# Router products by groups of four row tiles, and top lists without their last replacement

**Profile.** The page is one execution under the profiler, slowest core; times in us unless marked ns, Lnnn a source line. Parts: engine busy times, 40 slices in busy tenths (PEclk is TensorE's granted clock), DMA queues, the critical chain, the costliest instruction groups (busy, mean ns, idle before and its releaser), DMA issues.

```text
span 2496.9 us, 45219 instructions
## 1 busy us (share of the span) xinstructions
PE 2434.8 (98%) x18365; PEld 1915.9 (77%) x18365; DVE 1614.9 (65%) x1342; ACT 1354.5 (54%) x1253; POOL 266.7 (11%) x233
## 2 busy tenths in 40 slices
PE   7999999599999999999999999999999999999996
PEld 6988888577777777777777777777777777777775
DVE  5443538776767675767575757575767676767665
ACT  6322333365656565656565656565656565555555
POOL 0020033102020101020101010202010102020201
PEclk9999999699999999999999999999999999999998
DMA  6002243468787878787878787878787878787877
GB/s 203 26 26 68 80 150 110 173 236 295 283 297 281 299 278 303 275 306 272 308 270 312 266 314 264 316 262 318 260 321 259 321 261 319 260 321 261 318 287 283
DMA packets 295968, 628.14 MB, mean 252 GB/s; under 512 B 21360, under 2 KB 72688, under 8 KB 295536
## 3 DMA queue, kind: packets, MB, share of 16 engines
q1 hardware_dynamic: 284160, 587.87, 64.0%
q0 software_dynamic: 11632, 37.51, 5.0%
HBM read 599.10 MB, written 26.21 MB: 250 GB/s over the span
## 4 chain that ended last, share of the span: by engine, by line
PE 82%; DMA 2%; issue 2%; DVE 1%; ACT 1%; POOL 0%; POOLq 0%; SPq 0%; DVEq 0%; ACTq 0%
PE ps L381 21%; PE ps L382 20%; PE ps L383 20%; PE ps L1565 12%; PE ps L1573 6%; PE ps L1583 2%; PE ps L1464 1%; DMA raw<-in_w_gate_dram 1%; PE ps L1522 1%; DMA raw<-in_w_down_dram 1%; PE ps L1592 0%; PE ps L1456 0%; DMA xgs<-xn_dram,qidxT 0%; DVE spl_l L1217 0%; ACT spl_h L821 0%
## 5 line engine op out<-in xcount | busy, mean ns | idle before, releaser
L1217 DVE TENSOR_TENSOR spl_l<-raw,spl_h 128x2048 fp32r<-128x2048 f32 x528 | 1209.3, 2292 | 549.6 <-ACT spl_h L821 546.8
L821 ACT ACTIVATE spl_h<-raw 128x2048 fp32r<-128x2048 f32 x528 | 1011.9, 1917 | 588.4 <-PE ps L383 381.9
L381 PE MATMUL ps<-spl_h,xT 128*128 128x512 f32 x1408 | 554.4, 394 | 0.6 <-DVE spl_l L1217 0.6
L382 PE MATMUL ps<-spl_l,xT 128*128 128x512 f32 x1408 | 549.0, 390 | 0.0
L383 PE MATMUL ps<-spl_h,xT 128*128 128x512 f32 x1408 | 548.2, 389 | 0.0
L381 PEld LDWEIGHTS ps<-spl_h,xT 128*128 128x128 f32 x1408 | 264.4, 188 | 75.3 <-issue 19.4
L1565 PE MATMUL ps<-raw,xTs 128*32 128x256 f32 (+1 forms) x6144 | 314.6, 362 | 0.0
L383 PEld LDWEIGHTS ps<-spl_h,xT 128*128 128x128 f32 x1408 | 264.4, 188 | 56.0
L382 PEld LDWEIGHTS ps<-spl_l,xT 128*128 128x128 f32 x1408 | 264.5, 188 | 53.2
L381 PE MATMUL ps<-spl_h,g 128*128 128x512 f32 x704 | 278.3, 395 | 2.5 <-DVE spl_l L1217 2.5
L382 PE MATMUL ps<-spl_l,g 128*128 128x512 f32 x704 | 274.5, 390 | 0.0
(11 more groups left out here) (234 smaller groups left out, 2012.3 us busy)
## 6 DMA issues: line engine op xcount, KB each, us to landing
raw<-in_w_up_dram SPq DMA_DIRECT2D x352, 512.0 KB, 6.7
raw<-in_w_gate_dram SPq DMA_DIRECT2D x352, 512.0 KB, 8.3
raw<-in_w_down_dram SPq DMA_DIRECT2D x176, 1024.0 KB, 13.6
win_raw<-in_w_in_dram SPq DMA_DIRECT2D x16, 512.0 KB, 3.8
xt<-in_x_dram SPq DMA_DIRECT2D x10, 512.0 KB, 10.1
xr<-in_x_dram SPq DMA_DIRECT2D x10, 512.0 KB, 4.2
acc_dram<-xr SPq DMA_DIRECT2D x10, 512.0 KB, 2.7
xn_dram<-xn SPq DMA_DIRECT2D x10, 512.0 KB, 2.9
```

Of the source, the lines that this page charges most:

```text
L381: eng.matmul(o, a_h, b_h, start=first, stop=False, skip_group_check=True)
L382: eng.matmul(o, a_h, b_l, start=False, stop=False, skip_group_check=True)
L821: act.activation(spl_h[:, i % SPL, :], raw[:, slot_of(i), :], ACT.Copy).then_inc(sh_ok, 1)
L1217: dve.tensor_tensor(spl_l[:, i % SPL, :], raw[:, slot_of(i), :], spl_h[:, i % SPL, :].bitcast(F32), ALU.subtract).then_inc(sl_ok, 1)
```

**Timings so far.**

| | us |
|---|---|
| median of 3 runs | 2497.01 (2496.97 to 2498.56) |
| the profiled execution, its time | 2498.72 |
| the profiled execution, its span | 2496.9 |
| TensorE matmul busy | 2434.8 (98%) |
| VectorE busy | 1614.9 (65%) |
| ScalarE busy | 1354.5 (54%) |
| router products (L1464), first and last start | 323.3 and 449.6 |
| all turns of the lists (L1514 to L1516) start | 469.65 |
| first expert product starts | 484.78 |
| 20 idle turns at 438.30, ahead of the last tile's turn | 2.35 |
| 24 idle turns at 479.80, ahead of the first expert | 5.33 |
| wait of L1514 (turn of the lists) for VectorE | 15.3 |

**Reference program.**

```python
def expert_choice_moe(h, w_router, w_gate, w_up, w_down):
    xt = h.reshape(t, d)                                   # d = 1024
    logits = einsum("td,de->te", xt, w_router)             # 16 experts
    aff = softmax(logits, axis=-1)
    cap = 2 * t // 16                                      # 128 prompt rows, 32 sample rows
    gates, idx = top_k(aff.T, cap)
    xe = take(xt, idx, axis=0)
    ye = einsum("ecf,efd->ecd", silu(xe @ w_gate) * (xe @ w_up), w_down) * gates
    out = zeros_like(xt).at[idx].add(ye)

x = x + y_mix @ w_out
x = x + expert_choice_moe(rmsnorm(x, norm_ffn), ...)
```

**Modification.** The normed and turned rows of four tiles are kept in four buffers. The router weights, padded with zeros from 16 to 32 columns, become the stationary side, in one of four column groups for each tile; the turned rows, 128 columns, become the moving side. One group's logits arrive turned, 32 rows for a tile; ScalarE copies them out of PSUM, TensorE transposes them back, and VectorE copies them for softmax once a group. The squares of the row norm are written to the place of the normed rows, where they had a buffer of their own. GpSimd clears the padding once. The sixteenth round of each list leaves out its replacement.

```diff
-        xnT = at("xnT", 64 * KB, [P, KD, P])
+        xnT = [at(f"xnT{n}", o * KB, [P, KD, P]) for n, o in enumerate((64, 72, 16, 24))]
-        sq2 = at("sq2", 72 * KB, [P, D])
+        lgT = at("lgT", 79 * KB, [P, P])
-        wr = at("wr", 77 * KB + 896, [P, KD, E])
+        wr = at("wr", 78 * KB, [P, KD, CAPS])
...
@@ gpsimd
+            pool.wait_ge(u_done, PROJ + 1)
+            pool.memset(wr[:, :, E:CAPS], 0.0).then_inc(wr_ok, 1)
...
@@ scalar
+            def group_logits(n):
+                act.wait_ge(lg_ps, n + 1)
+                act.activation(lgT[:, :], bank(6)[:, 0:P], ACT.Copy).then_inc(lgT_ok, 1)
...
             def rows(t, s):
                 if t + 1 < TILES:
                     stage_hi(t + 1, 1 - s)
-                if t < TILES:
+                ends = [n for n in range(3) if t == GROUPS[n][1]]
+                if t < TILES and not ends:
                     part(t)
                 if t >= 1:
                     act.wait_ge(nT_ps, t + 2)
-                    act.wait_ge(lg_ps, t)
-                    act.activation(xnT[:, :, :], bank(4, 2).rearrange("p (k t) -> p k t", k=KD), ACT.Copy).then_inc(nT_ok, 1)
-                for n in range(2):
-                    if t == GROUPS[n][1]:
-                        group_exp(n)
-                        group_rows(n)
+                    if t > 4:
+                        act.wait_ge(lg_ps, (t - 1) // 4)
+                    act.activation(xnT[(t - 1) % 4][:, :, :], bank(4, 2).rearrange("p (k t) -> p k t", k=KD),
+                                   ACT.Copy).then_inc(nT_ok, 1)
+                if t < TILES and ends:
+                    part(t)
+                for n in ends:
+                    group_logits(n)
+                    group_exp(n)
+                    group_rows(n)
                 if t < TILES:
                     act.wait_ge(x2_ok, t + 2)
-                    act.activation(sq2[:, :], xr[:, s, :], ACT.Square, accum_out=ss[:, 2 + s:3 + s]).then_inc(ss_ok, 1)
+                    act.wait_ge(xn_out[s], 16 * (t // 2 + 1))
+                    act.activation(xn[:, s, :], xr[:, s, :], ACT.Square, accum_out=ss[:, 2 + s:3 + s]).then_inc(ss_ok, 1)
...
@@ vector
-                    dve.wait_ge(top_ok[h], 3 * r + 2)
-                    dve.match_replace(A[0:n, :], v[0:n, rs], A[0:n, :], -2.0).then_inc(top_ok[h], 1)
+                    if r < CAP // 8 - 1:
+                        dve.wait_ge(top_ok[h], 3 * r + 2)
+                        dve.match_replace(A[0:n, :], v[0:n, rs], A[0:n, :], -2.0).then_inc(top_ok[h], 1)
...
-            def logits(t):
-                dve.wait_ge(lg_ps, t + 2)
-                dve.tensor_copy(aff[:, 0, t:t + 1, :], bank(6)[:, 0:E]).then_inc(lg_ok, 1)
+            def group_logits(n):
+                a, b = GROUPS[n]
+                dve.wait_ge(lt_ps, n + 1)
+                dve.tensor_copy(aff[:, 0, a:b, :], bank(6)[:, P:2 * P].rearrange("p (q e) -> p q e", q=QS)[:, 0:b - a, 0:E]).then_inc(lg_ok, 1)
+                dve.wait_ge(lg_ok, n + 1)
...
             top(1, 6, 3)
-            logits(9)
-            dve.wait_ge(lg_ok, TILES)
+            group_logits(2)
             group_shift(2)
...
@@ tensor
-            def router(t):
-                pe.wait_ge(nT_ok, t + 1)
-                if t:
-                    pe.wait_ge(lg_ok, t)
+            def router(n):
+                a, b = GROUPS[n]
+                pe.wait_ge(wr_ok, 1)
+                pe.wait_ge(nT_ok, b)
+                if n:
+                    pe.wait_ge(lg_ok, n)
                 for k in range(KD):
-                    last = pe.matmul(bank(6)[:, 0:E], xnT[:, k, :], wr[:, k, :], start=(k == 0), stop=(k == KD - 1))
+                    for t in range(a, b):
+                        q = t - a
+                        last = pe.matmul(bank(6)[q * CAPS:(q + 1) * CAPS, 0:P], wr[:, k, :], xnT[t % 4][:, k, :],
+                                         start=k == 0, stop=k == KD - 1, skip_group_check=True)
                 last.then_inc(lg_ps, 1)
+
+            def logits_turned(n):
+                pe.wait_ge(lgT_ok, n + 1)
+                pe.transpose(bank(6)[:, P:2 * P], lgT[:, :], ident[:, :]).then_inc(lt_ps, 1)
...
-                half(t, s, 1, of_done, (lambda: router(t - 1)) if t else None)
-                for n in range(2):
-                    if t == GROUPS[n][1]:
-                        group_turned(n)
+                ends = [n for n in range(2) if t == GROUPS[n][1]]
+                half(t, s, 1, of_done, {1: lambda: router(ends[0]), 2: lambda: logits_turned(ends[0])} if ends else {})
+                for n in ends:
+                    group_turned(n)
...
             rows_turned(TILES - 1)
-            router(TILES - 1)
+            router(2)
+            logits_turned(2)
             group_turned(2)
```

More of the change, by code:

```diff
@@ L290, in build @@
         nT_ok = sem("nT_ok")
+        wr_ok = sem("wr_ok")
         lg_ps = sem("lg_ps")
+        lgT_ok = sem("lgT_ok")
+        lt_ps = sem("lt_ps")
         lg_ok = sem("lg_ok")
@@ L444, in _ @@
             sp.dma_start(gffn[:, :], norm_ffn.partition_broadcast(P)[:, 0, :]).then_inc(gffn_in, 16)
-            sp.dma_start(wr[:, :, :], w_router[0].rearrange("(k p) e -> p k e", p=P)).then_inc(gffn_in, 16)
+            sp.dma_start(wr[:, :, 0:E], w_router[0].rearrange("(k p) e -> p k e", p=P)).then_inc(gffn_in, 16)
             for s in range(2):
@@ L494, in _ @@
         def _(pool):
-            for s, n in ((of_done, 2), (x1_ok, 1), (x2_ok, 1), (xn_ok, 2), (nT_ps, 2), (lg_ps, 1),
+            for s, n in ((of_done, 2), (x1_ok, 1), (x2_ok, 1), (xn_ok, 2), (nT_ps, 2),
                          (acc_out[0], 16), (acc_out[1], 16), (xn_out[0], 16), (xn_out[1], 16),
@@ L811, in _ @@
                 rows(t, t % 2)
-            group_exp(2)
-            group_rows(2)
             def split_hi(e, i):
@@ L1132, in rows @@
                     top(*mid)
-                logits(t - 1)
                 for n in range(2):
                     if t == GROUPS[n][1]:
-                        dve.wait_ge(lg_ok, t)
+                        group_logits(n)
                         group_shift(n)
@@ L1175, in _ @@
             top(0, 15, 1)
-            dve.wait_ge(top_ok[0], CAP // 8 * 3)
+            dve.wait_ge(top_ok[0], CAP // 8 * 3 - 1)
             dve.tensor_scalar(i0f[:, :], i0[:, :], -float(HALF), None, ALU.add).then_inc(cast_ok, 1)
@@ L1186, in _ @@
             top(1, 10, 6)
-            dve.wait_ge(top_ok[1], CAP // 8 * 3)
+            dve.wait_ge(top_ok[1], CAP // 8 * 3 - 1)
             dve.wait_ge(pad_rt, 1 + QS)
@@ L1439, in _, with half @@
                     project(n, 512, T)
-            def half(t, s, h, done, between=None):
+            def half(t, s, h, done, between=()):
                 wh, wl = ((woc_h, woc_l), (wof_h, wof_l))[h]
                 for k in range(JH):
-                    if k == JH // 2 and between is not None:
-                        between()
+                    if k in between:
+                        between[k]()
                     for n in range(2):
@@ L1454, in rows_turned @@
                 pe.wait_ge(xn_ok, t + 3)
+                if t:
+                    pe.wait_ge(nT_ok, t)
                 for k in range(KD):
```

**Outcome.** Run time stayed within half a per cent, down by 0.32%.

The changed kernel takes 2488.72 us, the median of 6 runs (2487.65 to 2489.78), against 2496.99 us (2494.61 to 2498.56, 6 runs) before: a ratio of 0.9968, 95% interval 0.9957 to 0.9978, or 8.3 us less, with 5.5 to 10.7 us inside the interval.

The account below looks back on a forecast made before the run. TensorE was taken to bound the row tiles, then VectorE once TensorE was freed. 5.5 + 0.8 - 0.3 us and a few small logit copies made about 6.4 us saved: 2490.6 us, range 2487.0 to 2494.5.

Parts of the forecast that it names:

- TensorE sets the pace of these tiles: Row tiles ahead of the experts: TensorE sets the pace, a router product costing it 1.69 us in a 13.62 us period.
- Tiles 1 to 4: Row tiles 1 to 4: four times 1.8 us less 2.5 us for a group with its transpose, 4.7 us gained.
- TensorE would then wait for VectorE at tiles 5 to 7: Tiles 5 to 7: VectorE needs 40.3 us against three periods of 40.9 us, so about 0.6 us is gained.
- Tile 8: Row tile 8: a group of 2.5 us in place of 1.8 us, minus 0.7 us.
- some slack regained: At tile 8: unsized slack regained beside the minus 0.7 us, giving about 5.5 us by the second group's transposes.
- the last replacement: VectorE's 16 rounds from tile 8 to the lists: the chain only loses its last replacement, 0.77 us.
- the third group's detour: VectorE's chain to the lists: the third group's detour over ScalarE and a transpose may cost 0.3 us.
- The small logit copies: A few small logit copies saved, counted without a size of their own in the sum of about 6.4 us.
- The way to the other side: Ahead of the lists TensorE idles longer, its clock returns later; first expert runs some 15 us at half rate: 2499 us.

**Why the prediction was right, and which terms were off.**

The prediction gave 2490.6 us, 6.4 us faster, with a range of 2487.0 to 2494.5; 2488.72 us was measured.

The main cause of the gain is that four router products now pass TensorE at the same time. The eight products of one tile took 1.69 us before; the 32 products of a group of four tiles, each in its own column group, take 1.88 us. With the router stationary but each tile's products done alone, one tile took 1.86 to 1.88 us again, the second row sum of tile 8 started at 425.8 us, and nothing was left of the gain in the row tiles. With the groups kept but the rows stationary the kernel took 2511.66 us. So neither turning the product round nor collecting four tiles brings anything alone; the other parts of the change (the place of the squares, the cleared padding, the lists without their last replacement) were in both of these kernels too, and neither was faster than the kernel before. This is the case of the Trainium skill, "TensorEngine Tiling (Array Packing)", "When to Use Tiling": for a streaming side of 32 columns it lists swapping it with the stationary side and tiling the columns by four. The trace agrees for this side of 16 columns, padded to 32 (1.88 us for four tiles, 1.86 to 1.88 us for one).

Point by point:

- That TensorE sets the pace of these tiles before: right. The search of the first list shortened to half its columns, in the kernel before, changed nothing beyond the noise (2497.15 us, ratio 0.9998), and the second row sum of tile 8 came 0.5 us earlier, 0.4 us of which was there at tile 1.
- Tiles 1 to 4, forecast 4.7 us: the second row sum of tile 4 came 5.4 us earlier (369.02 to 363.65), of which 0.2 us was there at the start of the tiles. A group was put at 2.5 us; with its transpose and the gaps around it, it cost 0.4 us more than a single tile's 1.8 us: the span from the turn of tile 3's rows to that sum went from 8.32 to 8.74 us.
- That TensorE would then wait for VectorE at tiles 5 to 7: right. It waits 1.8 and 1.6 us for the normed rows of tiles 5 and 7, and with the shortened search in the changed kernel both waits vanish and the time falls to 2485.95 us. The size was off: the forecast had 40.3 us for VectorE's three tiles and a gain of 0.6 us. VectorE took 39.2 us (from the normed rows of tile 4 at 368.03 to those of tile 7 at 407.20), 13.8 us for a tile with five rounds rather than 14.2, and the gain from the turn of tile 4's rows to that of tile 7's was 2.0 us (41.2 to 39.2).
- Tile 8, a loss of 0.7 us: measured 0.6 us (8.29 to 8.93 us from the turn of tile 7's rows to the second row sum of tile 8). There the gain stands at 6.8 us, where the forecast had about 5.5. Its three terms make 4.6 us (4.7, 0.6 and -0.7); the other 0.9 us, "some slack regained", was not worked out, and no run shows it as a term of its own. What was measured instead is the three terms at 5.2, 2.0 and -0.6 us, and 0.2 us from before these tiles.
- From there to the lists, the last replacement 0.8 us less and the third group's detour 0.3 us more: the step that failed in size. The stretch is 45.3 us before and 45.4 us after. The replacement is worth 0.6 us where it is left out alone (44.7 us), but in the changed kernel VectorE stands still for 0.69 us until the third group's logits have been through ScalarE and the transpose. The two cancel. The detour alone does not make this wait: with the router stationary but each tile done alone, the detour is the same, the copy of the last logits starts without a wait, and the stretch is 44.7 us. There TensorE had waited 2.9 us for the last tile's rows and turned them in 1.09 us; in the changed kernel it had waited 5.0 us (3.2 us before the change), the granted clock was at 0.62 in the first microsecond of the turn and at 0.50 behind it, and the turn took 1.77 us. That the longer idle time brings the wait is what these rows suggest; no run changed it alone.
- The small logit copies, about 0.4 us of the sum: nothing of it shows. From the second row sum of tile 8 to the normed rows of tile 9, a stretch in which one such copy falls away, it is 18.18 us in both kernels.
- The way to the other side, TensorE idle for longer ahead of the lists and a clock that comes back later for the first expert: the first half came about, ahead of the last tile (5.0 us in place of 3.2), the second did not. From the turn of the lists to the first expert product it is 13.5 us after the change and 15.1 us before it.

So the limits of the row tiles came as forecast, TensorE first and VectorE behind it. That the sum lies within 2 us of the measured time is in part luck: the row tiles gave 1.3 us more than forecast, and the way to the lists 0.9 us less.

The lists thus come 6.8 us earlier (469.65 to 462.83), and that much of the 8.3 us is shown in the two profiles. The rest isn't shown to belong to the change. The last 24 idle turns ahead of the first expert, products that bridge TensorE's wait, took 5.33 us in the profile before, against 3.76 us after, which makes 1.6 us; but two kernels with the row tiles of before, one with the shortened search and one with the last replacements left out, needed 13.5 and 13.4 us from the turn of the lists to the first expert product, as the changed kernel did. And the experts' phase, the same code in all, took between 2011.6 and 2017.3 us from its first product to the end of the span in seven profiles. The interval of the ratio, 5.5 to 10.7 us, holds 6.8.

**What to carry to other kernels.**

Where a product has few columns on its moving side, look at what its records take: with 16 columns moving, one tile's products took 1.69 us here, only a tenth less than with 128 columns moving (1.86 to 1.88 us). Turn such a product round and fill all four column groups in one go, since one group alone costs as much as four. Before counting such a gain, put VectorE's hand-placed work of each tile beside the new period: here the rounds that fitted exactly into 13.6 us kept TensorE from 11.8 us. And when a detour is added near the end of a chain, read what its engine will wait for and at which clock, not only what the detour's instructions take: a wait of 0.69 us here ate a saving of 0.6 us.

**What the runs showed of the hardware that was not expected.**

- With four tiles' narrow products in one block (128 x 16 moving), as in the kernel with the groups kept and the rows stationary, TensorE was busy throughout, and its granted clock still fell from 1.00 (2.4 GHz, until 362) to 0.50 (1.2 GHz, 364 to 368). The 64 records took 9.05 and 9.51 us in the two blocks, where four single tiles took four times 1.69, or 6.8 us. Wide products behind the blocks ran at half for about 3 and 5 us more. Spread one tile at a time between wide products, the same instructions had left the clock at 1.00 in the kernel before, 320 to 419 (stretch; PE, PEld, DVE, ACT, POOL busy; granted clock, DMA share, GB/s):

```profile
320.00:419.00 99.00, 99.00 (x525) 83.87 (x523) 56.04 (x124) 37.64 (x56) 40.54 (x24) 1.00 0.34 121
```

- A column group alone is as slow as four: 16 records in 1.86 to 1.88 us, 64 in 1.88 us.
